# A two-layer hybrid decoder step on one core: the GLA decode ahead of the mLSTM output, the GLA gate's SiLU behind the first output units, and state updates by 64 columns with whole-tile carries

**Trace summary.** How to read it: one execution, slowest core, us unless ns; L and a number is a source line. 1 busy time by engine, 2 the same in 40 slices (tenths; PEclk the granted TensorE clock), 3 DMA queues, 4 the chain that set the end, 5 groups by cost and what they waited for, 6 DMA issues and landing times.

```text
span 2110.1 us, 35352 instructions
## 1 busy us (share of the span) xinstructions
PE 1886.1 (89%) x14245; PEld 1796.3 (85%) x14245; DVE 1192.0 (56%) x1787; ACT 874.6 (41%) x1305; POOL 186.5 (9%) x226
## 2 busy tenths in 40 slices
PE   4999999877999999969999897877999999999983
PEld 4988987776999999969889787767999999999983
DVE  3765444366333333346654344566787788788872
ACT  5542133614322222155321335244565555555542
POOL 2022200002000000010321000000000000000020
PEclk9999998798999999989999888988999999999995
DMA  4211021014933233222111210235777777778773
GB/s 147 82 51 42 21 72 55 26 64 166 373 94 105 74 96 108 76 55 83 41 41 31 72 45 26 64 109 157 249 265 231 235 262 244 242 248 260 226 219 86
DMA packets 74993, 271.20 MB, mean 129 GB/s; under 512 B 13728, under 2 KB 16176, under 8 KB 72832
## 3 DMA queue, kind: packets, MB, share of 16 engines
q1 hardware_dynamic: 63328, 219.77, 32.9%
q0 software_dynamic: 11552, 49.81, 7.1%
HBM read 234.22 MB, written 35.32 MB: 128 GB/s over the span
## 4 chain that ended last, share of the span: by engine, by line
PE 73%; DVE 14%; ACT 7%; issue 4%; DMA 2%; POOL 1%; DVEq 0%; POOLq 0%; SPq 0%; ACTq 0%
PE ps L633 71%; DVE sb_w_lo L2292 4%; DVE sb_s L1652 2%; ACT sb_s L1165 2%; DVE sb_s L1660 1%; DVE sb_afg L2328 1%; ACT sb_w_hi L1153 1%; ACT L1165 1%; DVE sb_h_lo L1652 1%; DVE sb_w_lo L1643 1%; PE ps L1093 1%; DMA sb_w_raw<-in_wd 1%; PE ps L750 1%; ACT sb_ga L1165 1%; POOL sb_y L491 0%
## 5 line engine op out<-in xcount | busy, mean ns | idle before, releaser
L633 PE MATMUL ps<-sb_h_hi,sb_w_hi 128*128 128x260 f32 x1952 | 578.7, 296 | 31.4 <-DVE sb_h_lo L1652 25.8
L633 PE MATMUL ps<-sb_h_hi,sb_w_lo 128*128 128x260 f32 x1952 | 563.2, 289 | 0.0
L633 PE MATMUL ps<-sb_h_lo,sb_w_hi 128*128 128x260 f32 x1952 | 562.5, 288 | 0.0
L633 PEld LDWEIGHTS ps<-sb_h_hi,sb_w_hi 128*128 128x128 f32 x1952 | 381.0, 195 | 46.6 <-issue 28.3
L1153 ACT ACTIVATE sb_w_hi<-sb_w_raw 128x1024 fp32r<-128x1024 f32 (+2 forms) x144 | 153.9, 1070 | 602.0 <-PE ps L633 601.9
L633 PE MATMUL ps<-sb_hg,sb_w_hi 128*128 128x320 f32 x1408 | 377.9, 353 | 15.3 <-DVE sb_w_lo L2292 8.5
L633 PEld LDWEIGHTS ps<-sb_h_lo,sb_w_hi 128*128 128x128 f32 x1952 | 380.7, 195 | 3.3 <-issue 3.1
L1582 ACT ACTIVATE sb_w_hi<-sb_w_raw 128x1024 fp32r<-128x1024 f32 (+1 forms) x241 | 276.1, 1146 | 251.3 <-PE ps L633 236.5
L633 PEld LDWEIGHTS ps<-sb_h_hi,sb_w_lo 128*128 128x128 f32 x1952 | 380.0, 195 | 0.0
L1643 DVE TENSOR_TENSOR sb_w_lo<-sb_w_raw,sb_w_hi 128x1024 fp32r<-128x1024 f32 (+2 forms) x144 | 181.6, 1262 | 324.6 <-ACT sb_w_hi L1153 324.6
L633 PE MATMUL ps<-sb_hg,sb_w_lo 128*128 128x160 f32 x1408 | 331.9, 236 | 0.0
(11 more groups left out here) (260 smaller groups left out, 2384.5 us busy)
## 6 DMA issues: line engine op xcount, KB each, us to landing
sb_w_raw<-in_wgu SPq DMA_DIRECT2D x223, 512.0 KB, 4.0
sb_w_raw<-in_wd SPq DMA_DIRECT2D x80, 704.0 KB, 6.8
sb_w_raw<-in_wz SPq DMA_DIRECT2D x62, 512.0 KB, 3.5
rows_y<-sb_s POOLq DMA_DIRECT2D x16, 1280.0 KB, 29.7
sb_w_raw<-in_wo SPq DMA_DIRECT2D x16, 384.0 KB, 3.1
rows_y<-sb_x POOLq DMA_DIRECT2D x16, 320.0 KB, 5.5
sb_x<-in_xT SPq DMA_DIRECT2D x8, 260.0 KB, 5.5
rows_h<-sb_rows POOLq DMA_DIRECT2D x5, 416.0 KB, 5.2
```

What stands on the lines that cost most here:

```text
L633: return pe.matmul(out, lhsT, rhs, start=start, stop=stop, skip_group_check=True)
```

**Timings so far.**

| | us |
|---|---|
| median of 3 runs | 2109.68 (2106.89 to 2114.77) |
| the profiled execution, its own time | 2111.83 |
| its span, first to last instruction | 2110.1 |
| PE busy | 1886.1 (89%) |
| PE weight loads busy | 1796.3 (85%) |
| DVE busy | 1192.0 (56%) |
| ACT busy | 874.6 (41%) |
| POOL busy | 186.5 (9%) |
| mean granted clock of PE | 0.937 |

**Reference program.**

```
x = x + concat[mLSTM | GDN | conv | GLA](RMSNorm(x) W_in) W_out
x = x + FFN(RMSNorm(x))        # dense SwiGLU in layer 0, 2 of 8 experts in layer 1
```

```
o     = (q * exp(G)) S + A v          # A: causal products of q and k with their decays
S_new = exp(G_last) * S + (k * exp(G_last - G))^T v
```

**Modification.** Each part is done in both layers.

1. PE and ACT do `tq` behind unit 8 instead of behind unit 7.
2. `gst` is split on PE into `gp` (product with the state) and `gs` (state update). `gp` of the next chunk goes ahead of the unit, `gs` stays behind it; DVE's `vn` and ACT's `gst` move ahead of the unit likewise.
3. The updates of mLSTM and GLA are made per head: 64 columns of keys into 64 partitions of PSUM. The other blocks stay zero, so DVE carries whole tiles (`wide_carry`): 2 instructions a chunk instead of 4. `st_v` counts 32 a layer instead of 48.
4. The GLA decode uses space of the mLSTM's keys and values (`SDL`, `DXL`) and PSUM banks 2 and 3. Its state is loaded behind `mlog`; `ld 0` stands ahead of DVE's `mout`, `ld 1` and `ld 2` around `hn 1`, `dx 6` and `dx 7` around PE's `hn 1`. `o 1` waits for the end of the decode, since it writes the same banks.
5. On ACT, `gate 2` moves behind `o 1`; `yhi 0` goes ahead of `hnb 1`. `ltok` waits for the first half of the norm step (`hsq_a`) alone.
6. `llog`, `lout` and `hn 2` each come one output unit earlier on PE.

```
-        ORDER_P = ["rnm", *Z[0:8], "tq", Z[8], Z[9], ("l2", 0), Z[10], ("l2", 1), Z[11], "gtok", Z[12],
+        ORDER_P = ["rnm", *Z[0:9], "tq", Z[9], ("l2", 0), Z[10], ("l2", 1), Z[11], "gtok", Z[12],
...
-                   ("glog", 3), Z[17], ("inv", 1), ("uw", 1), Z[18], "qe", "beta", Z[19], ("gst", 0), ("dx", 1),
-                   Z[20], ("gst", 1), ("dx", 2), Z[21], ("gst", 2), ("dx", 3), ("gst", 3), Z[22], "gout", Z[23],
+                   ("glog", 3), Z[17], ("inv", 1), ("uw", 1), Z[18], "qe", "beta", Z[19], ("gs", 0), ("dx", 1),
+                   ("gp", 1), Z[20], ("gs", 1), ("dx", 2), ("gp", 2), Z[21], ("gs", 2), ("dx", 3), ("gp", 3), ("gs", 3),
+                   Z[22], "gout", Z[23],
                    ("hn", 0), Z[24], "mbc", Z[25], ("dx", 4), Z[26], "mtok", "nq", ("dx", 5), Z[27], "mst", Z[28],
-                   "mlog", "lg", Z[29], "mout", Z[30], ("hn", 1), "ltok", "lst", OO[0], OO[1], ("dx", 6), OO[2],
-                   ("dx", 7), OO[3], "llog", OO[4], "lout", OO[5], ("hn", 2), OO[6], OO[7]] + END
+                   "mlog", "lg", Z[29], "mout", Z[30], ("dx", 6), ("hn", 1), ("dx", 7), "ltok", "lst", *OO[0:3], "llog",
+                   OO[3], "lout", OO[4], ("hn", 2), *OO[5:8]] + END
...
-                   "lk", "mout", Z[30], ("gate", 2), ("hnb", 1), "ltok", ("yhi", 0), ("yhi", 1), ("yhi", 2), "lst",
-                   "lsub", *OO[0:5], "lout", ("hna", 2), OO[5], ("hnb", 2), ("yhi", 3), OO[6], OO[7]] + END
+                   "lk", "mout", Z[30], ("yhi", 0), ("hnb", 1), "ltok", ("yhi", 1), ("yhi", 2), "lst",
+                   "lsub", *OO[0:2], ("gate", 2), *OO[2:4], "lout", ("hna", 2), OO[4], ("hnb", 2), OO[5], ("yhi", 3),
+                   *OO[6:8]] + END
...
-                   ("gd", 0), ("vn", 0), Z[19], ("carry", 0), ("gd", 1), Z[20], ("vn", 1), ("carry", 1), ("gd", 2), Z[21],
-                   ("vn", 2), ("carry", 2), ("vn", 3), ("carry", 3), ("gd", 3), Z[22], Z[23], ("hn", 0), Z[24], ("md", 0),
-                   Z[25], ("md", 1), Z[26], "mtok", ("md", 2), Z[27], "mst", Z[28], "mlog", "lg", Z[29], "lk", "mout", Z[30],
-                   ("hn", 1), ("ylo", 0), "lst", ("ylo", 1), ("ylo", 2), ("lsub", 0), OO[0], ("lsub", 1), ("ld", 0), OO[1],
-                   ("ld", 1), OO[2], ("ld", 2), OO[3], "llog", OO[4], OO[5], ("hn", 2), ("ylo", 3), OO[6], OO[7]] + END
+                   ("gd", 0), ("vn", 0), Z[19], ("carry", 0), ("gd", 1), ("vn", 1), Z[20], ("carry", 1), ("gd", 2), ("vn", 2),
+                   Z[21], ("carry", 2), ("vn", 3), ("carry", 3), ("gd", 3), Z[22], Z[23], ("hn", 0), Z[24], ("md", 0),
+                   Z[25], ("md", 1), Z[26], "mtok", ("md", 2), Z[27], "mst", Z[28], "mlog", "lg", Z[29], "lk", ("ld", 0), "mout", Z[30],
+                   ("ld", 1), ("ylo", 0), ("hn", 1), ("ld", 2), "lst", ("ylo", 1), ("ylo", 2), ("lsub", 0), OO[0],
+                   ("lsub", 1), *OO[1:3], "llog", *OO[3:5], ("hn", 2), ("ylo", 3), *OO[5:8]] + END
```

POOL:

```
                 store(O["mn"][l], NSO)
+                W(pool, "mlog_p", l)
+                state_in(l, SDL, "lS")
                 W(pool, "out_p", l, 4)
+                pool.wait_ge(sem["state_d"], l * 80 + 64)
                 pool.dma_start(YCL.rearrange("p j w -> p (j w)"), YCD[l]).then_inc(sem["state_d"], 16)
...
-                pool.wait_ge(sem["state_d"], l * 80 + 64)
-                pool.wait_ge(sem["h_lo"], l * 24 + 8 + OK1)
-                state_in(l, SDG, "lS")
-                state_out(l, 2, "lS", SDG)
+                state_out(l, 2, "lS", SDL)
```

PE, the updates, and DVE, the carries and the decode:

```
                     for hp in range(2):
-                        k = KD[:, c, hp * P:(hp + 1) * P]
                         a = hp * 256 if i == 1 else hp * P
-                        mm(M[c][:, a:a + P], k, VP[:, c, 2 * hp, :], True, False)
-                        last = mm(M[c][:, a:a + P], k, VP[:, c, 2 * hp + 1, :], False, True)
-                        if i == 1:
-                            last = mm(M[c][:, a + P:a + 2 * P], k, ones)
+                        for h in range(2):
+                            r = slice(h * DH, (h + 1) * DH)
+                            k = KD[:, c, hp * P + h * DH:hp * P + (h + 1) * DH]
+                            last = mm(M[c][r, a:a + P], k, VP[:, c, 2 * hp + h, :])
+                            if i == 1:
+                                last = mm(M[c][r, a + P:a + 2 * P], k, onesh[h])
...
+            def wide_carry(l, c, ps, decay, kinds):
+
+                for hp in range(2):
+                    stt(ST[:, c + 1, hp, 0:kinds, :], ST[:, c, hp, 0:kinds, :], decay[:, hp, c * C + C - 1:c * C + C],
+                        ps(hp), ALU.mult, ALU.add, "st_v")
...
                 if part == 0:
-                    dve.wait_ge(sem["state_d"], l * 80 + 80)
-                    tt(SDG, SDG, wide(GG[:, :, T:TOK]), ALU.mult)
-                    tt(DXG, wide(v), irep4, ALU.mult, "dx_v")
+                    W(dve, "lk_a", l, 1)
+                    W(dve, "z_evac", l, 29)
+                    dve.wait_ge(sem["state_d"], l * 80 + 64)
+                    tt(SDL, SDL, wide(GG[:, :, T:TOK]), ALU.mult)
+                    tt(DXL, wide(v), irep4, ALU.mult, "dx_v")
```

More of the change, by code:

```diff
@@ L318, in build @@
         SDM, DXM = ycut(3120, 2, NB, DH), ycut(2080, 2, NB, DH)
+        SDL, DXL = (GB[:, i:i + 2, 0:NB * DH].rearrange("p h (b e) -> p h b e", b=NB) for i in (2, 4))
         SCB = cut(0, 2, SW)
@@ L819, in qe, with gp, gs @@
                 pair_bc(96, 100, QB, None, "qe_p")
-            def gst(l, c):
+            def gp(l, c):
+                W(pe, "st_v", l, 4 * c)
+                for hp in range(2):
+                    last = mm(M[0][:, hp * P:(hp + 1) * P], ST[:, c, hp, 1, :], ST[:, c, hp, 0, :])
+                inc(last, "gst_p")
+            def gs(l, c):
                 if c == 0:
@@ L825, in gst @@
                     W(pe, "st_v", l, 4 * c)
-                    for hp in range(2):
-                        last = mm(M[0][:, hp * P:(hp + 1) * P], ST[:, c, hp, 1, :], ST[:, c, hp, 0, :])
-                    inc(last, "gst_p")
                 W(pe, "vn_v", l, c + 1)
@@ L948, in ltok @@
                 W(pe, "z_evac", l, 29)
-                W(pe, "hrs_a", l, 2)
+                W(pe, "hsq_a", l, 3)
                 tok(l, (KI[0][:, 0, :, :].rearrange("p c t -> p (c t)"), KI[0][:, 1, :, :].rearrange("p c t -> p (c t)")),
@@ L1372, in hnb @@
                 W(act, "hn_p", l, i + 1)
-                ex(sf.rearrange("p (a b) -> p a b", a=4), PS[:, 4:8, 0:HALF], ACT.Ln, scale=1.0 / DH,
+                name = "hsq_a" if i == 1 else "a_ord"
+                ex(sf.rearrange("p (a b) -> p a b", a=4), PS[:, 4:8, 0:HALF], ACT.Ln, name, scale=1.0 / DH,
                    bias=0.0 if i == 1 else EPSC)
-                own(act, "a_ord")
+                own(act, name)
                 ex(sf, sf, ACT.Exp, "hrs_a", scale=-0.5)
@@ L2053, in lst @@
                     own(dve, "st_v")
-                    carry(l, c, lambda hp: M[c][:, hp * P:(hp + 1) * P].rearrange("p (k e) -> p k e", k=1), GG, 1)
+                    wide_carry(l, c, lambda hp: M[c][:, hp * P:(hp + 1) * P].rearrange("p (k e) -> p k e", k=1), GG, 1)
             def lsub(l, part):
@@ L2101, in ld @@
                     done()
-                    tt(DXG, sums, wide(k), ALU.mult)
+                    tt(DXL, sums_l, wide(k), ALU.mult)
                     done()
-                    tt(SDG, SDG, DXG, ALU.add)
+                    tt(SDL, SDL, DXL, ALU.add)
                     done()
-                    tt(DXG, SDG, wide(q), ALU.mult, "dx_v")
+                    tt(DXL, SDL, wide(q), ALU.mult, "dx_v")
                 else:
                     W(dve, "dx_p", l, 7)
-                    tt(DXG, sums, irep4, ALU.mult)
+                    tt(DXL, sums_l, irep4, ALU.mult)
                     done()
-                    inc(dve.tensor_reduce(sm(6), DXG, AX.X, ALU.add), "dec_v")
+                    inc(dve.tensor_reduce(sm(6), DXL, AX.X, ALU.add), "dec_v")
             def taps(l, part):
```

36 lines of the change are left out of this document (19 added, 17 removed).

**Forecast.** TensorE, 73% of the chain, was taken as the bound, so time is won only in its waits or lost clock. 2.05 + 4.4 + 1.7 + 15.5 = 23.65 a layer, 47.3 in all, gives 2062 us; own range 2050 to 2077.

**After the run.** Faster: a run takes 2.3% less time than it did.

The changed kernel takes 2064.23 us (median of 4 runs, 2061.45 to 2065.32) against 2111.59 for the kernel before in runs beside it: ratio 0.9771, interval 0.9749 to 0.9793, 47.4 us less. In a later set of runs it came to 2061.81, ratio 0.9756 (0.9742 to 0.977). The profiled execution has 2065.32, its span is 2063.6, the mean granted clock 0.949 (0.937 before).

What follows compares the result with a forecast made beforehand.

Steps and rivals of the forecast that it cites:

- tq: `tq` moved behind unit 8: the unit covers its wait of 2.1 us for DVE; gain 2.05 us a layer.
- gst: `gst` split: three waits of 1.45 us replace two of 2.35, so the clock is kept; 4.4 us a layer taken, from 0 to 4.4.
- Updates: mLSTM state update by 64 columns: halves run side by side; gain 1.7 us a layer, GLA update counted as nothing.
- Carries: Eight whole-tile carries per stage on DVE take 3.2 us; gain of 2.0 on DVE's chain in the GLA stage.
- ld 0: First GLA decode step, ahead of `mout`: falls into DVE's idle time, its load lands in time; costs nothing.
- Norm: ACT's head norm behind unit 30: SiLU and its load (2.35 us) leave, two copies enter; ready at 412.9, 1.1 earlier.
- llog: `llog` starts at 437.0 instead of 457.2; 16.0 us gained after one output unit less in front.
- DVE binds: Between unit 30 and `llog`, DVE's chain ends at 437.0, TensorE's own work near 433, so DVE sets the time.
- low end of the range: 2050 us: the 1.5 a layer not lost, and `llog` at 433 with TensorE as bound, 4 more a layer.
- 1.5 taken off for the clock: Behind unit 30: new waits ahead of `dx 7`, in unit o0 and ahead of `llog` may lose clock; 17.0 becomes 15.5.
- Behind `llog`: TensorE does the same work; the wait of 1.75 us before `o2` shrinks to about 0.7.
- the waits only move: Rival: each removed wait returns at the next step, output units waiting for split weights; 2100 to 2118 us, chance 0.05.

Runs made afterwards that it cites:

- e3: Changed kernel with `tq` put back behind unit 7 on PE and ahead of unit 8 on ACT: 2068.01 us, ratio 0.9799 against the kernel before.
- e6: Kernel before, order unchanged, with matmuls that nobody reads filling the waits of `gst`: 2104.65 us, ratio 0.9962 against the kernel before.
- e9: Kernel before with only the split of `gst` added: 2105.24 us, ratio 0.9972 against the kernel before.
- e12: Changed kernel with `gst` in one piece again behind the units, second run of this: 2066.83 us, ratio 0.9784 against the kernel before.
- e1: Changed kernel with state updates by 128 columns and carries by blocks again: 2070.16 us, ratio 0.9804 against the kernel before.
- e4: Changed kernel with the GLA gate's SiLU ahead of the mLSTM's norm on ACT again: 2073.53 us, ratio 0.9815 against the kernel before.
- e7: Changed kernel with three steps on DVE and ACT turned round (`lsub`, `ylo 3`, a split): 2050.72 us, ratio 0.9706 against the kernel before.
- e10: The reordered changed kernel (2050.72 us) with unread matmuls in four more waits (`beta`, both of `mbc`, `dx 7`): 2054.77 us, ratio 0.9738 against the kernel before.
- e11: The changed kernel itself, run again in a later set: 2061.81 us, ratio 0.9756 against the kernel before.

**Why the prediction was right, point by point.**

The forecast was 2062, the medians are 2064.2 and, in the second set, 2061.8. By steps, a layer:

- **`tq`:** taken at 2.05, measured 2.9 (`tq` column, and e3). Its wait took the wait of 0.44 ahead of the first l2 sum with it, which the prediction left in; the 0.4 that remain lie in the same stretch, under no wait that the trace names.
- **`gst`:** taken at 4.4, measured 3.3 and 2.9. The mechanism was right: waits of 1.43 as forecast (1.45), the gain from the clock (e6, e9). The new order takes 23.3 from the end of `dx 1` (260.4) to unit 22 (283.7), not 22.3: a unit was put at 5.6, where it holds TensorE 5.85 (262.30 to 268.15), and where a wait follows, `dx` counts its whole 1.88 and `gp 3` its 0.71, not the 1.75 and 0.45 to the next start. In the finished kernel a part of it is lost again in other units (e12). The ground for taking the whole gain, that 1.45 is nearer to the 2.10 that kept the clock than to the 2.35 that lost it, doesn't hold as a rule (last section). That the waits of 1.43 keep it is borne out: the stretch takes 25.4 to 26.1 in every run with the split.
- **Updates:** a gain of 1.7 taken, 1.5 measured. The nearest row, the pair in row groups, pointed the right way for column halves. The GLA update takes 1.99, not 3.74 as in e1; it shows in no total, as forecast, since DVE's carries end later.
- **Carries:** 3.2 for eight taken, 2.73 measured. That they stand on the path is shown by e1: 2.2 to 2.7 at `llog`.
- **`ld 0`:** forecast to cost nothing, and so it is: POOL issues the load at 368.96, landing takes 4.0, `ld 0` uses it at 390.39. From unit 28 to the end of unit 30 layer 0 takes 50.0 us, before 50.2.
- **Norm:** ready 7.6 after unit 30 by the sum, 7.4 measured (406.43), and e4 shows that the SiLU's 2.35 would have come back as 2.4 on DVE. ACT's loads of 1.28 stand back to back with the functions, as in the earlier trace rows; in the trace of after the Ln starts at 402.98, as the load from 401.69 ends. The drain that the Trainium skill (ScalarE: Activation LUTs, What ACT_TABLE_LOAD costs) adds to each load isn't there either.
- **`llog`:** forecast 31.7 after unit 30, measured 30.6, just under the 31 to 33 given as a sign of being right: the carries took 0.5 less than the sum has, the norm 0.2, and the 0.3 allowed for carries waiting for their updates wasn't needed. "DVE binds" was half of it: three waits for DVE lie in front (1.05, 1.90, 0.87), but the second exists because DVE's split stood behind ACT's exponentials (the 1.86 at 422.56). e7 takes it away and `llog` comes 2 earlier. The low end of the range, with TensorE as the bound 4 us earlier, wasn't reached.
- **1.5 taken off for the clock:** the loss is there, 1.7 in `dx 7` and `ltok` (e10 against e7), but it cost nothing, since DVE bound behind it. From unit 30 to the sums of squares that open the feed-forward the layer is 17.1 and 17.0 shorter, against 15.5 taken.
- **Behind `llog`:** the prediction had the wait of 1.75 before `o2` shrink to 0.7 because `hn 2` has three units behind it. That one is gone, but 1.23 ahead of unit 7 and 1.65 in `o2` have come in its place, together 1.1 more. Both end with DVE's addition of an output unit (5 and 7) that stands behind other work, `ylo 3` and a split; e7 turns these round, and both go. This step was wrong. It shows in no total because the clock made up for it: behind the 1.75 the kernel before ran at 0.63, behind the 1.65 the changed kernel runs at 1.00, and as many records take 3.05 us instead of 4.57. That is nearly all of the 1.6 by which layer 0 is shorter from the end of `o 7` to those sums (2.1 in layer 1). No term had that; here the sum came out by luck. Windows of two units of `o2` behind the wait, before, then after:

```profile
490.60:495.20 4.60, 4.57 (x25) 4.57 (x26) 2.42 (x3) 0.64 (x1) 0.00 (x0) 0.63 0.73 215
470.20:473.30 3.10, 3.05 (x25) 3.05 (x26) 1.31 (x2) 1.21 (x2) 0.00 (x0) 1.00 0.60 169
```

- **Sum:** 24.8 and 24.3 by these terms; the stretches outside them give back 1.7 in layer 0 (2.7 between unit 22 and the end of unit 27, of which unit 27 with 7.8 instead of 6.3 is 1.5; the `tq` stretch wins 1.4 more than the 2.9 counted) and win 0.4 in layer 1. Forecast 23.65. Behind layer 1's mixers the profiled execution is 2.3 longer than that of before (e11's 0.8), which no part of the change touches. That the total gain, 47.4, meets the 47.3 of the forecast to 0.1 is thus luck: the terms are off by up to 1.6 each, and the second set has 50.2.

Of the rivals, none came at its price: no wait above 4 us on DVE in the stretch, update records 0.055 apart, no drain at a change of half. Of *the waits only move* a small part did: the 1.23 and 1.65 above. The Trainium skill (TensorEngine Tiling (Array Packing), Key Properties) has a drain between modes: from the last record of unit 27 (345.29) to the first of the update are 0.21 us, where two records of the unit are 0.12 apart. That is all there is room for, against the 1.5 won.

**What to carry to other kernels.**

When a large wait is taken out by moving work, read the waits that remain for the order of the engine that ends them: three swaps of steps on DVE and ACT were worth 11 to 13.5 us, more than any one of parts 1 to 3 of the change (parts 1 and 3 by medians: 3.8 to 6 and 6 to 8). A wait's price on TensorE is its length plus the clock behind it; fillers in place of the wait (e6) tell the two apart, and are worth trying as a remedy only where nothing else binds behind. Value a part by its own stretch of the timeline, in each layer, before the total.
